# Experts packed into passes of 128 rows, with the rows stationary in four column tiles

## The chip, the cores and the metric

One core of a Trainium2 chip. The metric is the device time of one execution in microseconds (us), the median of three runs. Everything runs in float32 where nothing else is said.

## What is computed

A two-layer encoder trunk over 1024 tokens of width 1024. Each layer is a mixing part (attention and pooling) and then a mixture of 32 experts of which each token uses two. The change is in the second part, which the reference writes so (cut):

```python
D_MODEL, SEQ, DEPTH, N_EXPERTS, TOP_K, D_FF_EXPERT = 1024, 1024, 2, 32, 2, 256
# per token: an expert group, then the two best of its 8 experts, with a gate for each
xs = hf[slot_tok]                      # rows of the normed input, sorted by expert
def expert_block(args):
    xb, e = args
    return (jax.nn.silu(xb @ w_gate[e]) * (xb @ w_up[e])) @ w_down[e]
y = zeros.at[slot_tok].add(ys * slot_w[:, None])   # back to the tokens, times the gate
```

`w_gate` and `w_up` are 1024 x 256 per expert, `w_down` is 256 x 1024, so an expert has three matrices of 1 MB each, and a layer 96 of them.

## The kernel before

Every layer runs through four stages on all engines, with a barrier between them: phase 1 (norm, one projection, attention inputs), phase 2 (attention, output projection, routing logits), phase 3 (the experts), and an overflow stage, which does blocks only if an expert has more than `CAP` = 96 tokens. In these runs it has none to do. At the start of phase 1 of the next layer, and at the end of the program, the two rows that phase 3 wrote per token are read back from `y_dram` and added with their gates.

Phase 3 first ranks the tokens within each expert (`route`, `rank_tokens`). It then takes the 32 experts one after the other, each with up to 96 rows. For one expert:

- DVE builds a one-hot matrix `OH` (L1552) from the ranks; TensorE multiplies it with `cols` (`slot_ids`, L896) and DVE turns the result into two row numbers per slot, one for reading and one for writing (L1557, L1559).
- POOL gathers the 96 rows from `h_dram` into `G` with an indirect DMA (L598). An empty slot reads row 0, and its write is skipped.
- TensorE turns the rows into the banks `PA` and `PB` (`turn_rows`, L904); ACT and DVE copy them to `gT` (L1111, L1180).
- TensorE multiplies (`up_matmuls`, L911): the weights are the stationary operand, 128 x 128 at a time, and the 96 turned rows are moving. Gate and up are two banks, `GATE` and `UP`, already with the hidden index on the partitions.
- ACT takes SiLU (L1118) and DVE the product `hh` (L1579).
- TensorE multiplies down (`down_matmuls`, L918): `hh` is stationary, the weights move 512 columns at a time. ACT and DVE copy the result to `Y` (L1122, L1584), and POOL scatters it to `y_dram` (L604).

TensorE's order is written by hand: gate and up of expert e, slot ids of e+2, turning of e+1, down of e. Each float32 matmul appears in the trace as two matmul records, each with its weight load; a transpose is one.

The weights of an expert go into one of four slots of 24 KB per partition (`slot`, used in turn; the last expert has a fifth). The SP queue issues the three loads (`load_expert`, L592) once the slot's last user has finished `down`; experts 0, 2 and 3 are loaded during phase 2. The loads of the next layer's `w_in` go into the same region at the end of phase 3: three groups of rows, after the down of experts 28, 29 and 31 (L1865).

Other lines that appear in rows: L753 (`scores`) multiplies 64 partitions against 512 columns; its eight records are four on partitions 0 to 63 (two halves of one attention map) and then four on partitions 64 to 127 (the next map). L756 does the same with 96 partitions. L788 (`values_mla`) has 64 stationary columns and writes two heads in turn, into partitions 0 to 63 and 64 to 127. L775 is the same kind of product at the full width of 128. L766 and L809 are transposes. L656 is the first projection of phase 1.

Of the kernel before, what the change touches and what calls it, by code (L numbers as in the profile page):

```python
# [31 lines left out]
P = 128  # L32
SEQ = 1024
# [30 lines left out]
NLOG = NG + NE  # L64
OOB = 4096
# [38 lines left out]
class Counts:  # L104
# [22 lines left out]
    def loop(self, eng, key, first, end, by=1):  # L127
# [19 lines left out]
        'ta': 153,  # L147
        'tb': 153,
# [15 lines left out]
        'oh': 34,  # L164
        'g0': 17,
        'g1': 17,
        'w0': 24,
        'w1': 24,
        'w2': 24,
        'w3': 21,  # L170
        'w4': 3,
        'h': 32,
        'ya': 32,
        'yb': 32,
# [4 lines left out]
         'ta': 153,  # L179
         'mine': 153,  # L180
# [8 lines left out]
         'gf': 32,  # L189
         'dn': 32,  # L190
         'yf': 32,
         'small': 1},
 'dve': {'phase': 20,
         'step': 405,
         'tb': 153,
         'mine': 153,
# [16 lines left out]
         'ids': 34,  # L213
         'silu': 32,
         'up': 32,
         'dn': 32,
         'yf': 32,
# [9 lines left out]
          'ids': 34,  # L227
          'ya': 32,
          'yb': 32,
          's0': 16,  # L230
          's1': 16,
          'g0': 17,
          'g1': 17},
# [9 lines left out]
        'dn': 32,  # L243
        'xc': 8,
        'pv': 48,
        'g1': 17,
# [14 lines left out]
        'p3': {'ta': 4,  # L261
               'tb': 4,
               'oh': 4,
               'g0': 2,
               'g1': 2,
               'w0': 3,
               'w1': 3,
               'w2': 3,
               'w3': 3,
               'h': 4,  # L270
               'ya': 4,
               'yb': 4}},
 'act': {'p1': {'ta': 8, 'mine': 8, 'x': 2, 'pf': 10, 'qst': 2},
         'p2': {'ta': 22, 'mine': 22, 'biased': 16, 'max': 8, 'xup': 4},
         'p3': {'ta': 4, 'mine': 4, 'gf': 4, 'dn': 4, 'yf': 4}},
# [21 lines left out]
         'p3': {'step': 4,  # L297
                'tb': 4,
                'mine': 4,
                'ids': 4,  # L300
                'silu': 4,
                'up': 4,
                'dn': 4,
                'yf': 4}},
 'pool': {'p1': {'var': 6},
          'p2': {'var': 2},
          'p3': {'ids': 4,
                 'ya': 4,
                 'yb': 4,
                 's0': 2,  # L310
                 's1': 2,
                 'g0': 2,
                 'g1': 2}},
# [8 lines left out]
        'p3': {'dn': 4}}}  # L322


def program(nc, x, w_in, w_uq, w_ukv, pool_w, w_out, w_router, w_gate, w_up, w_down,
# [8 lines left out]
    with ctx, nc.allow_low_precision(reason="whole numbers below 2**24 become indices"):  # L334
# [31 lines left out]
        class Lay:  # L366
# [56 lines left out]
        gT = L.take(KD, CAP)  # L423
        sg, hh = L.take(2, CAP), L.take(2, CAP)
        Y = L.take(2, D)
        iota = L.take(SEQ + CAP)
        rank = L.take(NE + 2, NT)
# [5 lines left out]
        eids = L.take(4, 2).bitcast(U32)  # L433
        OH = work[:, L.at:L.at + NT * CAP].bitcast(BF16).rearrange("p (r t s) -> p r t s", r=2, t=NT)
        L.at += NT * CAP
        n = (NE + 2) * NT * 3 // 2
        cols = work[:, L.at:L.at + n].bitcast(BF16).rearrange("p (e t c) -> p e t c", e=NE + 2, t=NT)
        L.at += n
# [4 lines left out]
        c_x = [flat(wreg, i * D, (D,)) for i in range(NT)]  # L443
# [13 lines left out]
        GATE, UP = (PS[:, b * HALF:b * HALF + 2 * CAP].rearrange("p (f s) -> p f s", f=2) for b in range(2))  # L457
        DN = PS[0:CAP, SEQ:2 * SEQ]
        IDS = [PS[0:CAP, (4 + r) * HALF:(4 + r) * HALF + 3] for r in range(2)]
# [13 lines left out]
            "onehot_ready", "ids_full", "ids_ready", "gathered0", "gathered1", "gate_full", "up_full", "silu_ready",  # L473
            "h_ready", "down_full", "y_free", "ya_ready", "yb_ready", "scattered0", "scattered1",
            "w0_loaded", "w1_loaded", "w2_loaded", "w3_loaded", "w4_loaded",
            "x_combined", "x2_loaded", "cur_loaded", "held_loaded", "cy_loaded", "cx_half", "cx_ready", "cx_stored",
            "o_w", "o_onehot", "o_ids", "o_conv", "o_g", "o_t", "o_ev", "o_gu", "o_silu", "o_h", "o_dn", "o_y",
            "o_s", "o_free"]
        s = namedtuple("Semaphores", names)(*[sem(name) for name in names])
        wload = [s.w0_loaded, s.w1_loaded, s.w2_loaded, s.w3_loaded, s.w4_loaded]  # L480
# [14 lines left out]
        def steady(eng):  # L495

            eng.sem_inc(s.carried, 1)
# [25 lines left out]
        def overflow_tensor(pe, layer, ready, up_matmuls, down_matmuls):  # L523
            with further_blocks(pe, layer, ready, ((s.o_ids, 1), (s.o_t, 1), (s.o_gu, 1), (s.o_dn, 1))) as (e, c, b):
                pe.wait_ge(s.o_onehot, b + 1)
                for i in range(NT):
                    t = pe.matmul(IDS[0], OH[:, 0, i, :], cols[:, e, i, :], start=(i == 0), stop=(i == NT - 1))
# [9 lines left out]
                up_matmuls(slot[3][:, 0:KD * FF], GATE)  # L537
                up_matmuls(slot[3][:, KD * FF:2 * KD * FF], UP).then_inc(s.o_gu, 1)
                pe.wait_ge(s.o_h, b + 1)
                down_matmuls(slot[3][:, 2 * KD * FF:]).then_inc(s.o_dn, 1)  # L540

        def overflow_scalar(act, layer, ready):
            with further_blocks(act, layer, ready, ((s.o_silu, 1),)) as (e, c, b):
                act.wait_ge(s.o_gu, b + 1)
                act.activation(sg[:, :, :], GATE, ACT.Silu).then_inc(s.o_silu, 1)

        def overflow_vector(dve, layer, ready):
            raised = ((s.o_onehot, 1), (s.o_conv, 2), (s.o_ev, 2), (s.o_h, 1), (s.o_y, 2))
            with further_blocks(dve, layer, ready, raised) as (e, c, b):
                dve.tensor_tensor(OH[:, 0, :, :], iota[:, bass.ds((c + 1) * CAP, CAP)].unsqueeze(1).broadcast_to([P, NT, CAP]),  # L550
# [14 lines left out]
                for half in range(2):  # L565
                    dve.tensor_copy(Y[0:CAP, 0, half * HALF:(half + 1) * HALF],
                                    DN[:, half * HALF:(half + 1) * HALF]).then_inc(s.o_y, 1)

# [1439 lines left out]
```

## Time and profile before

| | |
|---|---|
| median of three runs | 2482.52 us (2482.31 to 2486.16) |
| the profiled execution | 2483.97 us, span 2482.1 us |
| TensorE busy | 2202.3 us, 89% |
| DVE, ACT, POOL busy | 1103.0, 558.9, 344.7 us |
| expert loop of the first layer | 825.0 to 1206.2 us |
| gate and up records (L911) | 4096, down records (L918) 512 |
| weight loads | 192 of 1024 KB |

A busy TensorE is not TensorE at its peak, since matmuls are pipelined and their ends are modelled; the distance from one start to the next is the better measure. The granted clock is the share of full speed (2.4 GHz) that TensorE was given. The DMA share is the mean busy share of the core's 16 DMA engines.

### The profile page before, as it was taken

What the parts mean: (1) busy time and instruction counts of PE and PEld (TensorE: products, weight loads), DVE (VectorE), ACT (ScalarE), POOL (GpSimd) and SP (SyncE); (2) the same over time, 40 slices, a digit from 0 to 9 for tenths busy, and PEclk for the clock granted to TensorE, in tenths of its full rate; (3) what the DMA queues carried; (4) which work ended last, traced back from release to release, by engine and by line L of the source; (5) the groups of instructions that cost most, each with busy time, mean ns of one, the idle gap of its engine ahead of it and who ended that gap; (6) DMA issues with size and microseconds to landing.
All of it is one profiled execution on the core that took longest, in us unless ns stands there. A gap on an engine that the chain in (4) does not pass through costs nothing.

```text
span 2482.1 us, 35487 instructions
## 1 busy us (share of the span) xinstructions
PE 2202.3 (89%) x12472; PEld 1485.6 (60%) x12472; DVE 1103.0 (44%) x2103; ACT 558.9 (23%) x1034; POOL 344.7 (14%) x243
## 2 busy tenths in 40 slices
PE   6999959999998799999488998699999979999991
PEld 3544525666655688888354554356656648888881
DVE  3454447766665322222134453566666652222223
ACT  1111113443433111111011111243433421111110
POOL 1121133000000111111002121500000001111110
PEclk9999969999999899999799999699999989999996
DMA  5101031211113788887521110421111157888875
GB/s 217 43 38 38 34 144 54 99 52 51 60 58 145 277 324 321 312 326 276 191 102 51 76 59 32 146 86 52 60 58 61 49 202 291 325 310 320 323 248 221
DMA packets 91905, 380.42 MB, mean 153 GB/s; under 512 B 12848, under 2 KB 14000, under 8 KB 73392
## 3 DMA queue, kind: packets, MB, share of 16 engines
q1 hardware_dynamic: 72432, 314.49, 34.3%
q0 software_dynamic: 14784, 43.53, 5.3%
q10 hardware_dynamic: 4608, 21.37, 2.1%
q8 instruction: 44, 0.72, 0.1%
q14 instruction: 37, 0.30, 0.0%
HBM read 324.83 MB, written 62.91 MB: 156 GB/s over the span
## 4 chain that ended last, share of the span: by engine, by line
issue 57%; PE 31%; POOL 7%; DMA 2%; DVE 1%; POOLq 1%; SPq 0%; ACT 0%; DVEq 0%; ACTq 0%
PE PS L911 19%; PE PS L918 9%; POOL st L1635 4%; PE PA L904 1%; PE PB L904 1%; POOL wreg L1657 1%; DMA work<-y_dram 1%; POOL wreg L1646 1%; PE PS L896 1%; POOL put L1658 1%; DMA y_dram<-work 0%; POOLq L502 0%; DMA work<-h_dram,work 0%; DVE wreg L1593 0%; DMA q_dram<-work 0%
## 5 line engine op out<-in xcount | busy, mean ns | idle before, releaser
L1635 POOL TENSOR_TENSOR st<-st,cst 128x4 f32<-128x4 f32 (+3 forms) x80 | 149.8, 1872 | 1381.8 <-DVE st L1392 497.0
L1180 DVE COPY work<-PB 128x512 f32<-128x512 f32 (+1 forms) x250 | 161.3, 645 | 269.6 <-PE PB L690 107.4
L911 PEld LDWEIGHTS PS<-work,wreg 128*128 128x128 f32 x2176 | 252.8, 195 | 18.6 <-issue 18.6
L911 PE MATMUL PS<-work,wreg 128*128 128x96 f32 x2176 | 252.4, 278 | 1.8 <-DVE work L1180 1.8
L646 PE MATMUL PS<-wreg 128*128 128x512 f32 (+2 forms) x640 | 241.2, 530 | 2.4 <-ACT wreg L987 2.4
L911 PEld LDWEIGHTS PS<-work,qreg 128*128 128x128 f32 x1920 | 219.1, 192 | 15.2 <-issue 15.2
L827 PE MATMUL PS<-wreg,work 128*128 128x512 f32 x512 | 227.5, 598 | 0.7
L911 PE MATMUL PS<-work,qreg 128*128 128x96 f32 x1920 | 218.4, 275 | 0.0
L1364 DVE CUSTOM_DVE_ANT_0 work<-PS,wreg 128x1024 f32<-128x1024 f32 x128 | 152.5, 1220 | 99.3 <-PE PS L753 97.6
L1055 ACT ACTIVATE work<-work,mn 128x1024 f32<-128x1024 f32 x128 | 146.8, 1147 | 201.5 <-DVE mn L1364 199.7
L1579 DVE TENSOR_TENSOR work<-work,PS 128x192 f32<-128x192 f32 x64 | 22.7, 354 | 367.8 <-PE PS L911 367.8
L646 PEld LDWEIGHTS PS<-wreg 128*128 128x128 f32 x640 | 119.9, 192 | 105.3 <-issue 90.6
L646 PE MATMUL PS<-wreg,work 128*128 128x512 f32 (+2 forms) x480 | 181.4, 531 | 0.0
L827 PEld LDWEIGHTS PS<-wreg,work 128*128 128x128 f32 x512 | 94.8, 190 | 122.1 <-issue 118.7
L775 PEld LDWEIGHTS PS<-qreg,work 128*128 128x128 f32 x1024 | 120.3, 192 | 42.1 <-issue 40.8
L646 PEld LDWEIGHTS PS<-wreg,work 128*128 128x128 f32 x480 | 90.1, 193 | 76.5 <-issue 65.5
L775 PE MATMUL PS<-qreg,work 128*128 128x128 f32 x1024 | 128.4, 278 | 6.5 <-ACT work L1064 6.4
L598 POOL DMA_INDIRECT work<-h_dram,work x68 | 65.8, 968 | 447.7 <-DVE work L1559 447.0
L1584 DVE COPY work<-PS 96x512 f32<-96x512 f32 x64 | 44.0, 688 | 184.2 <-PE PS L918 184.2
L918 PE MATMUL PS<-wreg,work 128*96 128x512 f32 x272 | 122.4, 592 | 0.0
L918 PE MATMUL PS<-qreg,work 128*96 128x512 f32 x240 | 108.0, 592 | 0.0
L1059 ACT ACTIVATE work<-PS,mn 128x1024 f32<-128x1024 f32 x64 | 71.3, 1114 | 162.3 <-DVE mn L1367 162.3
(192 smaller groups left out, 2809.8 us busy)
## 6 DMA issues: line engine op xcount, KB each, us to landing
wreg<-in_w_gate SPq DMA_DIRECT2D x34, 1024.0 KB, 4.9
wreg<-in_w_up SPq DMA_DIRECT2D x34, 1024.0 KB, 7.8
wreg<-in_w_down SPq DMA_DIRECT2D x34, 1024.0 KB, 10.3
qreg<-in_w_gate SPq DMA_DIRECT2D x30, 1024.0 KB, 4.9
qreg<-in_w_up SPq DMA_DIRECT2D x30, 1024.0 KB, 7.8
qreg<-in_w_down SPq DMA_DIRECT2D x30, 1024.0 KB, 10.5
out<-work SPq DMA_DIRECT2D x32, 512.0 KB, 2.6
wreg<-in_alibi SPq DMA_DIRECT2D x16, 1024.0 KB, 5.6
```

The costliest lines, as they stand in the source:

```text
L598: return pool.indirect_dma_start(out=G[0:CAP, r, :], out_offset=None, in_=h_dram[:, :], in_offset=bass.IndirectOffsetOnAxis(ap=eids[0:CAP, ...
L646: t = pe.matmul(PS[:, c * HALF:c * HALF + w], hT1[odd][:, k, :], win[:, k, c0:c0 + w], start=(k == 0), stop=(k == KD - 1))
L775: t = pe.matmul(OD[:, u, :], AT[0][:, k, :], V[:, k, u * DV:(u + 1) * DV], start=(k == 0), stop=(k == NT - 1))
L827: t = pe.matmul(OUT[half], catT[:, k, :], wo[:, k, half * HALF:(half + 1) * HALF], start=(k == 0), stop=(k == 5))
L904: t = pe.transpose(bank[:, k * CAP:(k + 1) * CAP], G[0:CAP, r, k0 + k:D:KD], ident[0:CAP, 0:CAP])
L911: t = pe.matmul(bank[:, f, :], w[:, k * FF + f * P:k * FF + (f + 1) * P], gT[:, k, :], start=(k == 0), stop=(k == KD - 1))
L918: t = pe.matmul(DN[:, half * HALF:(half + 1) * HALF], hh[:, f, :], w[:, f * D + half * HALF:f * D + (half + 1) * HALF], start=(f == 0), st ...
L1055: act.activation(E[:, m % 4, :], SC[:, m % 2, :], ACT.Exp, scale=-1.0, bias=mn[:, m:m + 1], accum_out=rs[:, m:m + 1]).then_inc(s.exp_done, 1)
L1059: act.activation(E[:, m % 4, :], S[m % 2], ACT.Exp, bias=mn[:, m:m + 1], accum_out=rs[:, m:m + 1]).then_inc(s.exp_done, 1)
L1180: t = dve.tensor_copy(dst, src)
L1364: dve.tensor_tensor_reduce(SC[:, m % 2, :], S[m % 2], bias[:, u, :], 1.0, 3.0e38, ALU.add, ALU.min, mn[:, m:m + 1]).then_inc(s.biased, 1)
L1635: pool.tensor_tensor(st[:, 2, c0:c0 + w], st[:, 1, c0:c0 + w], cst[:, K_NH:K_NH + w], ALU.pow).then_inc(s.rstd_ready, 1)
```

## The change

Four experts are packed into three passes of 128 rows. Pass 0 holds the 96 slots of expert 0 and the first 32 of expert 1; pass 1 the other 64 of expert 1 and the first 64 of expert 2; pass 2 the 96 of expert 3 and the last 32 of expert 2. The 128 rows are four bands of 32, and each band belongs to one expert.

In gate and up and in down, the turned rows are now the stationary operand, 32 columns (one band) at a time, and the weights move past them, 512 columns at a time. Each band's result goes to its own 32 partitions of the same bank, so that the four bands are column tiles of the array. Gate and up share one bank `GU` (256 columns each). As the hidden values now have the rows on the partitions, `turn_hidden` transposes them (two transposes a pass) and DVE copies them to `hT`. TensorE's order is: gate and up of pass p, down of pass p-1, slot ids of pass p+3, the hidden transposes of p, turning of the rows of p+2. `gT` is doubled.

A slot is freed in two parts: gate and up are loaded again when the last pass that uses them has done its gate and up (`gu_full`), down when the last pass has done its down (`down_full`). The fourth expert of a group has two slots in turn. The one-hots are 128 wide, built by two operations; the ids take the second number by a bitwise operation, and a gather now skips empty slots. In the diff, after TensorE's functions come the loop bodies of DVE, POOL and SP. The next layer's `w_in` rows are all issued before the last pass has ended, and the tiles read back at the end of the program sit at another place.

```diff
+PASSES = (((0, 0, CAP, 0), (1, CAP, P, 0)),
+          ((1, 0, 64, P - CAP), (2, 64, P, 0)),
+          ((3, 0, CAP, 0), (2, CAP, P, 64)))
+NPASS = len(PASSES) * NE // GRP
...
-                for f in range(2):
-                    for k in range(KD):
-                        t = pe.matmul(bank[:, f, :], w[:, k * FF + f * P:k * FF + (f + 1) * P], gT[:, k, :],
-                                      start=(k == 0), stop=(k == KD - 1))
...
+            def gate_up(t, g, r, later):
+                evacuated(ta, later)
+                evacuated(tb, later)
+                for x in ((0, 1), (2,), (3,))[t]:
+                    pe.wait_ge(gu_loaded[home(x, g)], gul[home(x, g)].next(2))
+                for k in range(KD):
+                    for b in range(P // BAND):
+                        rows = slice(b * BAND, (b + 1) * BAND)
+                        m = pe.matmul(GU[rows, :].rearrange("p (m n) -> p m n", m=2), gT[r][:, k, rows],
+                                      gate_up_of(home(expert_in(t, b), g))[:, :, k, :],
+                                      start=(k == 0), stop=(k == KD - 1))
+                m.then_inc(s.gu_full, 1)
+
+            def down(t, g):
+                pe.wait_ge(s.th_kept, thk.next())
+                pe.wait_ge(s.ya_ready, ya.next())
+                pe.wait_ge(s.yb_ready, yb.next())
...
+                for half in range(2):
+                    ns = slice(half * HALF, (half + 1) * HALF)
+                    for f in range(2):
+                        for b in range(P // BAND):
+                            rows = slice(b * BAND, (b + 1) * BAND)
+                            m = pe.matmul(DN[rows, ns], hT[:, f, rows], down_of(home(expert_in(t, b), g))[:, f, ns],
+                                          start=(f == 0), stop=(f == 1))
+                m.then_inc(s.down_full, 1)
...
+                def body(j, first, last):
+                    for p in range(6):
+                        t, g, r = p % 3, p // 3, p % 2
+                        gate_up(t, g, r, int(not (last and p == 5)))
+                        if not (first and p == 0):
+                            down((t + 2) % 3, (p + 5) % 6 // 3)
+                        if not (last and p >= 3):
+                            slot_ids(j * 2 + (g + 1), t, 1 - r)
+                        turn_hidden()
+                        if not (last and p >= 4):
+                            turn_rows(r)
...
+                    for p in range(6):
+                        t, g, r = p % 3, p // 3, p % 2
+                        if not (last and p >= 2):
+                            onehot(j * 2 + (p + 4) // 3, (p + 4) % 3, r)
                         dve.wait_ge(s.silu_ready, silu.next())
+                        dve.tensor_tensor(hh, sg, GU[:, FF:2 * FF], ALU.mult).then_inc(s.hm_ready, 1)
+                        if not (first and p == 0):
+                            keep_y(1 - r)
+                        if not (last and p >= 3):
+                            slot_ids(t, (p + 3) % 6)
+                        dve.wait_ge(s.th_full, thf.next())
+                        dve.tensor_copy(hT, TH).then_inc(s.th_kept, 1)
+                        if not (last and p >= 4):
+                            keep_rows(r)
...
+                    for p in range(6):
+                        r = p % 2
+                        if not (first and p == 0):
+                            scatter((p + 5) % 6, 1 - r)
+                            if not (first and p == 1):
+                                freed(r)
+                        if not (last and p >= 3):
+                            gather((p + 3) % 6, 1 - r)
...
+                def group(e, g, first, no_fourth):
+                    used(s.gu_full, guf.next())
+                    gu_next(e + 4, 0)
+                    if not first:
+                        used(s.down_full, dn.next())
+                        dn_next(e + 2, 2)
+                        dn_next(e + 7, 3 + g)
+                    used(s.gu_full, guf.next())
+                    gu_next(e + 5, 1)
+                    used(s.down_full, dn.next())
+                    dn_next(e + 4, 0)
+                    used(s.gu_full, guf.next())
+                    gu_next(e + 6, 2)
+                    if not no_fourth:
+                        gu_next(e + 11, 4 - g)
+                    used(s.down_full, dn.next())
+                    dn_next(e + 5, 1)
```

## Rows read from the trace of the kernel before

**Rows 1.** The page: the span, TensorE's share, DMA by slices

```profile
span 2482.1 us, 35487 instructions
PE 2202.3 (89%) x12472; PEld 1485.6 (60%) x12472; DVE 1103.0 (44%) x2103; ACT 558.9 (23%) x1034; POOL 344.7 (14%) x243
DMA  5101031211113788887521110421111157888875
```

**Rows 2.** Busy time by stretches; last come granted clock, DMA share, GB/s

```profile
900.00:1137.00 237.00, 237.00 (x1767) 194.94 (x1766) 54.02 (x121) 34.20 (x65) 38.12 (x41) 1.00 0.87 320
...
20.00:30.00 10.00, 10.00 (x22) 5.12 (x23) 1.88 (x6) 0.00 (x0) 0.00 (x0) 1.00 1.01 422
...
1246.00:1250.00 4.00, 3.40 (x6) 1.95 (x7) 2.33 (x8) 0.67 (x2) 0.00 (x0) 0.50 0.96 367
```

**Rows 3.** The chain that ended last, 990 to 1020: start, us, what

```profile
1001.75 3.44 PE PS L918 x8
1005.19 7.12 PE PS L911 x64
1012.31 0.32 PE PS L896 x8
1012.63 0.51 PE PA L904 x4
1013.13 0.45 PE PB L904 x4
```

**Rows 4.** Who waited for whom, 900 to 1137: total, times, longest

```profile
POOL work L598 <- DVE work L1559: 123.1, 20, 6.2
DVE work L1579 <- PE PS L911: 112.7, 20, 5.6
```

**Rows 5.** Timeline of TensorE: the first layer's expert loop begins and ends

```profile
825.01 1.38 PE L911 MATMUL PS<-work,wreg 128*128 128x96 f32 x5 [0.91 <-DVE work L1180]
...
1202.64 3.60 PE L918 MATMUL PS<-wreg,work 128*96 128x512 f32 x8
```

**Rows 6.** Timeline of TensorE: tiled and untiled matmuls, with the record after them

```profile
400.12 1.97 PE L788 MATMUL PS<-work,qreg 128*64 128x128 f32 x32 [1.12 <-DVE work L1180]
402.02 0.66 PE L766 MATMUL PB<-cst,work 128*128 128x128 f32 x4
...
405.54 1.99 PE L753 MATMUL PS<-qreg,wreg 64*128 64x512 f32 x8
407.47 0.66 PE L809 MATMUL PA<-cst,work 128*128 128x128 f32 x4
...
1603.50 2.05 PE L775 MATMUL PS<-qreg,work 128*128 128x128 f32 x16
```

**Rows 7.** DMA queues, 900 to 1137: packets, MB, share of 16 engines

```profile
q1 hardware_dynamic: 11210, 63.00, 71.0%
q0 software_dynamic: 4480, 12.86, 16.3%
```

**Rows 8.** DMA issues of the whole page: median us from issue to landing

```profile
qreg<-in_w_gate SPq DMA_DIRECT2D x30, 1024.0 KB, 4.9
...
qreg<-in_w_down SPq DMA_DIRECT2D x30, 1024.0 KB, 10.5
...
work<-h_dram,work POOLq DMA_INDIRECT x68, 4.3
```

**Rows 9.** DMA issues around each layer's last scatter, the same columns

```profile
y_dram<-work POOLq DMA_INDIRECT x1, 8.2
...
y_dram<-work POOLq DMA_INDIRECT x1, 3.6
```

**Rows 10.** Groups of instructions, 900 to 1137: busy us, mean ns

```profile
L1552 DVE TENSOR_TENSOR work<-work 128x768 bf16<-128x768 f32 x21 | 19.8, 944 | 0.0
...
L1584 DVE COPY work<-PS 96x512 f32<-96x512 f32 x20 | 13.8, 688 | 57.6 <-PE PS L918 57.6
...
L1118 ACT ACTIVATE work<-PS 128x192 f32<-128x192 f32 x20 | 6.6, 330 | 52.8 <-PE PS L911 52.8
```

**Rows 11.** Timeline of TensorE and its weight loads at the start of layer 2

```profile
1243.88 1.11 PE L639 MATMUL PB<-cst,work 128*128 128x128 f32 x4 [37.64 <-DVE work L1236]
...
1247.61 0.34 PEld L656 LDWEIGHTS PS<-wreg,work 128*128 128x128 f32 x1 [0.52 <-issue]
...
1250.75 0.19 PEld L656 LDWEIGHTS PS<-wreg,work 128*128 128x128 f32 x1 [0.24 <-issue]
```

More of the change, by code:

```diff
@@ L163 @@
         'mask': 1,
[L164 to L174, printed above, removed]
+        'oh': 24,
+        'g0': 12,
+        'g1': 12,
+        'gu0': 16,
+        'gu1': 16,
+        'gu2': 16,
+        'gu3': 8,
+        'gu4': 8,
+        'dn0': 8,
+        'dn1': 8,
+        'dn2': 8,
+        'dn3': 4,
+        'dn4': 4,
+        'hm': 24,
+        'thk': 24,
+        'idr': 24,
+        'ya': 24,
+        'yb': 24,
         'wrs': 1,
@@ L212 @@
          'rank': 1,
[L213 to L217, printed above, removed]
+         'ids': 24,
+         'silu': 24,
+         'th': 24,
+         'dn': 24,
+         'yf': 24,
          'out': 16,
@@ L226 @@
           'inv': 4,
[L227 to L233, printed above, removed]
+          'ids': 24,
+          'ya': 24,
+          'yb': 24,
+          's0': 12,
+          's1': 12},
  'sp': {'phase': 20,
@@ L441, in program @@
         assert L.at <= WORK, L.at
-        c_x = [flat(wreg, i * D, (D,)) for i in range(NT)]
+        c_x = [flat(wreg, 2 * SLOT + i * D if i < SLOT // D else (i - SLOT // D) * D, (D,)) for i in range(NT)]
         RING = 6
@@ L945, in phase3 @@
-                with n.loop(pe, "p3", 0, NE // 4 - 1) as j:
-                    body(j, False)
-                body(NE // 4 - 1, True)
-                gth[1].next()
+                slot_ids(0, 2, 0)
+                turn_rows(1)
+                def body(j, first, last):
[9 more added lines that the diff above has]
+                            turn_rows(r)
@@ L950, in _ @@
+                body(0, True, False)
+                with n.loop(pe, "p3", 1, NPASS // 6 - 1) as j:
+                    body(j, False, False)
+                body(NPASS // 6 - 1, False, True)
+                down(2, 1)
+                idr.next()
             pe.wait_ge(s.consts_loaded, 22)
@@ L1629, in _ @@
             sct = [n.on(scattered[r], f"s{r}", 16) for r in range(2)]
-            gth = [n.on(gathered[r], f"g{r}", 16) for r in range(2)]
             def rsqrt(c0, w):
@@ L1856, in phase2, with used, load_next, load_rows @@
                 steady(sp)
-            def load_next(layer, before):
-                sp.dma_start(cur[:, :], small[layer]).then_inc(s.cur_loaded, 16)
-                for ks, used in (((0, 1), before[0]), ((2, 3, 4), before[1]), ((5, 6, 7), before[3])):
-                    sp.wait_ge(s.down_full, used)
-                    steady(sp)
+            def used(sem, v):
+                sp.wait_ge(sem, v)
+                steady(sp)
+            def load_next(layer, gu_used, dn_used):
+                def load_rows(*ks):
@@ L1867, in phase3 @@
+                load_rows(4, 5)
             def phase3(layer):
                 sp.dma_start(iota, slots_iota).then_inc(s.iota_loaded, 16)
-                load_expert(sp, layer, 1, 1, wload[1])
-                sp.wait_ge(gathered[1], gth.next())
-                steady(sp)
-                gth.next(NE // 2)
-                load_expert(sp, layer, NE - 1, 4, wload[4])
-                def body(j, last):
-                    for q in range(3 if last else 4):
-                        sp.wait_ge(s.down_full, dn.next())
-                        steady(sp)
-                        load_expert(sp, layer, j * 4 + q, q, wload[q])
@@ L1881, in phase3, with gu_next, dn_next @@
-                with n.loop(sp, "p3", 1, NE // 4 - 1) as j:
-                    body(j, False)
-                body(NE // 4 - 1, True)
+                load_expert(sp, layer, 1, 1, gu_loaded[1], dn_loaded[1])
+                used(gathered[1], gth.next())
+                gth.next(NPASS // 2 - 1)
+                load_expert(sp, layer, 3, 4, gu_loaded[4], dn_loaded[4])
+                def gu_next(e, q):
+                    load_gate_up(sp, layer, e, q, gu_loaded[q])
+                def dn_next(e, q):
+                    load_down(sp, layer, e, q, dn_loaded[q])
@@ new lines, in phase3 @@
+                group(0, 0, True, False)
+                group(GRP, 1, False, False)
+                with n.loop(sp, "p3", 1, NE // (2 * GRP) - 1) as j:
+                    group(j * (2 * GRP), 0, False, False)
+                    group(j * (2 * GRP) + GRP, 1, False, False)
+                group(NE - 2 * GRP, 0, False, True)
+                used(s.down_full, dn.next())
+                dn_next(NE - 2, 2)
+                dn_used = dn.last(), dn.next(), dn.next()
+                gu_used = guf.next(), guf.next(), guf.next()
```

437 lines of the change are left out of this document (239 added, 198 removed).

## The prediction

> **What bounds the kernel now.** Read the page first: TensorE is busy 89% of the span, and the DMA row has two humps of 7 to 8 tenths, one per layer, where the experts run [rows 1]. The stretch table narrows that: from 900 to 1137 us, inside the first layer's expert loop, TensorE is busy 237.0 of 237.0 us at full granted clock, while the DMA engines are busy 0.87 of the time at 320 GB/s [rows 2]. The chain of waits then says it outright: in this stretch it never leaves TensorE. One expert is 3.44 (down) + 7.12 (gate and up) + 0.32 (slot ids) + 0.51 + 0.45 (turning the next rows) = 11.84 us [rows 3]. The table of waits shows the same from the other side: POOL waits for DVE's ids, DVE for the matmuls of L911, so nobody is late but TensorE [rows 4]. The loop runs from 825.01 to 1206.24 [rows 5], 381.2 us = 32 x 11.84 + 2.3 for filling; the second layer repeats it. So two resources matter here: TensorE's matmul time, and behind it a DMA stream with 13% of slack.
>
> **What the change does to TensorE.** Gate and up take 64 records per expert, since each float32 matmul leaves two. They go at 7.12/64 = 0.111 us each for 96 moving columns, hardly less than the 128-column ones [rows 3, 6]: the weight load of 128 columns sets that pace. Down goes at 3.44/8 = 0.430 us for 512 columns. Four experts cost 4 x 11.84 = 47.4 us.
>
> After: three passes per four experts. In each, gate and up are 8 k-steps x 4 bands, two records each, 512 moving columns, 32 columns of rows stationary; down is 2 halves x 2 f x 4 bands likewise. That is 64 + 32 = 96 records of 0.430 us if one goes at a time, and 24 steps of 0.430 if the four bands go side by side. Everything hangs on which.
>
> The trace has no stretch of four tiles, but two of two. L788 writes two 64-column tiles in turn: 32 records of 128 moving columns begin at 400.12, and the next matmul begins at 402.02, 1.90 us or 0.059 each; L775, full width with the same 128 columns, takes (2.05 - 0.28 for the last one's length)/15 = 0.118 each [rows 6]. Two columns of tiles work at once and each keeps its pace. L753 is the sharper row: its 8 records are four on one half of the partitions, then four on the other. They end for the next matmul after 407.47 - 405.54 = 1.93 us, which is 4 x 0.430 + 0.21 [rows 6]. The second four did not wait for the first four to start. The Trainium skill (TensorE: Matmul & The Clock Gate, Part 3, "The mechanism") says that matmuls start and end strictly in program order. By that rule L753 would take 7 x 0.430 = 3.0 us, so this trace disagrees, and I weigh the rule below as a rival only.
>
> So I take 0.430 per step of four. Bounds: nothing lower, as one tile's own stream needs it; 1.72 if nothing overlaps. The 0.2 that L753 and L788 show beyond their steps is what a tiled stretch costs going in and out; gate_up and down follow each other, so it is paid once a pass. A pass is 24 x 0.430 = 10.32, + 0.20, + 0.32 ids, + 0.23 for two hidden transposes (half of PB's 0.45), + 0.96 for turning the rows = 12.03; I take 12.1. Four experts: 36.3 against 47.4.
>
> **What DMA can give.** In the 237 us (20.0 experts) queue 1 moved 63.00 MB in 71.0% and queue 0, the gathers and scatters, filled 16.3% [rows 7]. Weights cost 168/20 = 8.41 us per expert (374 GB/s), rows 1.93 us for 96 gathered and on average 64 scattered (2048 over 32), 12.1 ns a row. After the change a gather skips empty slots, so a group of four moves 256 + 256 rows: 6.2 us. Its weights are 12.58 MB: 33.6 us at 374 GB/s, 29.8 at the 422 GB/s of 20 to 30 us, where the engines were never idle [rows 2]. A group thus needs 36.0 to 39.8 us. I take 38.5, nearer the slow end because that end is from this loop, and less than it because each burst before starts from idle engines. So DMA becomes the bound, by 2.2 us a group.
>
> Does the slot plan let it run without gaps? A unit is 1 MB, (38.5 - 6.2)/12 = 2.69 us, and rows take 2.07 a pass. SP issues 2 units after gate_up of pass 0 (next group's first), 2 after the down that follows, 2 + 1 in pass 1, 4 + 1 in pass 2. The tightest need is expert e+5: issued 6.9 us into pass 1, wanted at the next pass 0, two passes less 6.9 us away. That leaves 17 us, room for its own 2 units and some 3 queued before it. A unit from issue to landing costs 4.9 us alone and 10.5 as the third [rows 8], so the plan can keep the engines fed. In the first group only 2 and 3 units are issued in passes that could take (12.1 - 2.07)/2.69 = 3.73: idle 1.73 + 0.73 units = 6.6 us.
>
> **The sum.** The first gate_up waits for one more turning, one more id set and wider one-hots: 0.96 + 0.32 + 0.3 later, 826.6. The weights needed before the last group are 76 units from 833.5 on: 833.5 + 6.6 + 76 x 2.69 + 21 x 2.07 + 2 of latency = 1090. TensorE alone would be there at 826.6 + 21 x 12.1 = 1080.7, so DMA is later by 9. The last group, without ids and mostly without turning: 11.7 + 10.7 + 10.7 + 4.4 for the last down with its copy = 37.5. End 1127.5 against 1206.2: 78.7 saved per layer. The first layer's last scatter took 8.2 us beside three loads of the next w_in, the second's 3.6 without them [rows 9]; these loads now go out before the last pass, some 3 us saved. The profiled execution took 2484.0 (span 2482.1), 1.5 above the median. 2484.0 - 2 x 78.7 - 3 = 2323.6, less 1.5 = **2322**.
>
> **Costed at nothing.** DVE per pass: one-hot 0.944 x 4/3 = 1.26, the product about 0.4, the copy of Y 0.69, some 0.75 for five small operations on ids, 0.4 for the hidden copy, 0.69 for the rows (the small ones estimated from those by their columns) [rows 10]: 4.2 of 12.1. SiLU (0.33) and product end 1 us after gate_up, under down's 3.44; without that cover a pass is 1 us longer (24 a layer). The hidden copy is done 1.4 us after the ids, under gate_up's 6.9. TensorE's new wait before slot ids is for ids a pass old. POOL waits for the scatter before last, issued a pass ago, and behind it stands the gather for three passes on, needed a pass later against 4.3 us to landing; if it were late, rows would be turned late and the next gate_up stands behind them. On SP an expert's gate and up wait behind a down load in order, at most one down, 3.6 us. The extra one-hot sits behind the last keep and is due a pass on. If DMA holds TensorE up for over 2 us in one place its clock may fall: after the 37 us pause before layer 2 the granted clock was 0.50 for 4 us, and loads were idle 0.52 us between each other instead of 0.24 [rows 2, 11]. TensorE has that 2.2 us slack per group to lose, so I add nothing.
>
> **Rivals.**
> A, the forecast: four side by side, DMA sets the pace. With the bounds: TensorE-bound 2 x 88 + 3 less gives 2303; at 39.8 a group 2 x 71 + 3 gives 2337, and a few stalls reach 2360. Chance 0.66.
> B, four streams together are slower than two: each tile reads its own 512 columns. The rows show two without loss and nothing of four. A step of 0.56 makes the pass 1.8 + 24 x 0.56 = 15.2 and the last group 47, ending at 1193: 13 saved a layer, 2453. Break-even is a pass of 15.8, a step of 0.58. The Trainium skill (same page, "Measured speedup vs the span model") has four row tiles at 3.07 times and three column tiles at 2.38 times; by 3.07 the step would be 0.56. Chance 0.10.
> C, DMA stays at 320 GB/s with its gaps, because slots are freed too late: a group moves 14.7 MB, 45.9 us; each of the seven then saves 1.5 and the last 10: 20 a layer, about 2440. Against it: parts of slots are freed earlier than before. Chance 0.08.
> D, slower: records start strictly in order. The two of one band follow each other, so only neighbours of different bands overlap, a step is 0.86, a pass 22.4, a layer 826.6 + 21 x 22.4 + 68 = 1365, 159 more: 2800. It decides as soon as the step passes 0.58. L753 speaks against it, but that was tiles by rows, and L788's pairs fit both. This is the time that the page's rule of strict order would give. Chance 0.12.
> E, no overlap: a pass 43, about 3800. L788 excludes it for two tiles. Chance 0.02. Another 0.02 for no change.
>
> Within 0.2% (5 us) is no change, about what can be told here. Faster: A, B, C = 0.84, less 0.01; same 0.03; slower 0.14. The likeliest case's own range is 2300 to 2360; to hold 8 in 10 it must reach over C and B, to 2460.
>
> **What would show it.** Right: in the expert loop the matmuls of gate_up take about 6.9 us per pass and of down 3.4, the DMA row stands at 9 and near 370 GB/s or more, the passes are near 12.8 us with TensorE waiting for in_w_gate or in_w_up once per group, and the loop is near 301 us. Wrong: gate_up at 9 (B) or 13.8 (D); DMA slices below 9 while TensorE waits (C); or a wait of hidden transposes on DVE. A slow spell of the clock in these waits would make the forecast too low.

## The result

The changed kernel takes 2301.3 us (median of four runs, 2299.3 to 2304.2) against 2482.4: 0.927 of the time before, 95% interval 0.9254 to 0.9286. The forecast was 2322 with a range of 2300 to 2460. The direction held, and so did the step on which the forecast rests, four tiles side by side. The bound that I named for the new kernel, DMA, did not hold (run e6 below), and the time lies at the fast edge of the range, 21 us below the point and 1.3 us inside. In a second comparison, on another chip, the changed kernel took 2301.9 us, 0.9272 (0.9259 to 0.9285).

The profiled execution took 2300.5 us, span 2298.7. First the page of the changed kernel, the rows that answer to [rows 1] and the one of GB/s:

```profile
span 2298.7 us, 34310 instructions
PE 2016.4 (88%) x12264; PEld 1065.6 (46%) x12264; DVE 1113.5 (48%) x2181; ACT 526.0 (23%) x970; POOL 323.2 (14%) x207
DMA  6101031211111379999721110403211115899995
GB/s 234 46 28 55 27 128 56 92 56 66 62 55 55 156 294 399 393 406 365 263 95 50 75 58 37 156 19 110 70 58 55 63 38 221 334 397 397 387 362 235
```

Both humps of the DMA row are shorter and stand at 9. The stretch table of the changed kernel, 900 to 1080 us, inside the first expert loop, against the first row of [rows 2]:

```profile
900.00:1080.00 180.00, 176.94 (x1690) 64.59 (x1686) 56.31 (x146) 23.36 (x45) 31.75 (x29) 1.00 1.00 400
```

TensorE is now idle 3 of 180 us, and the mean DMA share is 1.00 at 400 GB/s, before 0.87 at 320. It is a mean: a short stretch can still lie below it, as this one, at whose start SP issues four loads:

```profile
928.50:931.50 3.00, 3.00 (x32) 0.69 (x24) 0.42 (x1) 0.11 (x1) 0.00 (x0) 1.00 0.78 254
```

The chain of waits of the changed kernel, 930 to 1020 us (start, us, what), against [rows 3]. L967 is gate and up, L983 down, L956 the turning of rows, and the first line is a gather on its way:

```profile
934.57 9.68 DMA work<-h_dram,work
...
944.37 0.71 PE PA L956 x4
945.07 0.45 PE PB L956 x4
945.52 7.00 PE PS L967 x64
952.52 3.43 PE PS L983 x32
...
956.52 0.44 PE PA L956 x4
956.96 0.45 PE PB L956 x4
957.42 7.00 PE PS L967 x64
```

64 records of gate and up take 7.00 us and 32 of down 3.43. One at a time they would take 27.5 and 13.8. A pass is 957.42 - 945.52 = 11.90 us (forecast 12.1). The next two lines of L967 stand at 981.80 and 993.70, so three passes from one gather wait to the next take 981.80 - 945.52 = 36.28 us instead of 3 x 11.90 = 35.7. What TensorE waited for, 900 to 1080, from its table of waits (total, times, longest):

```profile
PE PA L956 <- DMA work<-h_dram,work: 3.1, 5, 1.4
```

It is the gathered rows, once per group of four experts, and never a weight. Two lines of the timeline show the loop's begin and end, to set beside [rows 5], and two lines of the DMA view, 900 to 1080, answer to [rows 7], one more to the gather in [rows 8]:

```profile
825.54 7.50 PE L967 MATMUL PS<-wreg,work 128*32 128x512 f32 x64
...
1112.80 3.64 PE L983 MATMUL PS<-qreg,work 128*32 128x512 f32 x32 [0.78 <-DVE work L1680]
```

```profile
q1 hardware_dynamic: 11030, 61.66, 85.4%
q0 software_dynamic: 4320, 10.12, 14.3%
...
work<-h_dram,work POOLq DMA_INDIRECT x14, 9.3
```

The loop is 825.54 to 1116.44, 290.9 us instead of 381.2. The weights run at 61.66 MB in 153.7 us, 401 GB/s instead of 374, and gathers and scatters at 393 instead of 333. But a gather now lands 9.3 us after its issue; it was 4.3.

Where the 183.4 us came from, by starts and ends in the two timelines: layer 1 up to the loop's end 1206.2 - 1116.4 = 89.8, from there to the end of the second loop 91.3 (its loop ends at 2251.0, before at 2432.1), and 2.3 in the tail.

### The profile page after: what moved, and what is told of

Same layout as the page of the kernel before. It is cut to its first block, busy times and chain, and to the rows that moved or that the text cites. A ratio compares the mean times of both kernels' runs of the same rounds, so it can differ in the third digit from the quotient of the medians.

```text
span 2298.7 us, 34310 instructions
## 1 busy us (share of the span) xinstructions
PE 2016.4 (88%) x12264; PEld 1065.6 (46%) x12264; DVE 1113.5 (48%) x2181; ACT 526.0 (23%) x970; POOL 323.2 (14%) x207
## 4 chain that ended last, share of the span: by engine, by line
issue 63%; PE 19%; DMA 8%; POOL 7%; DVE 2%; POOLq 1%; SPq 0%; ACT 0%; PEldq 0%; DVEq 0%; ACTq 0%
PE PS L967 11%; DMA work<-h_dram,work 6%; PE PS L983 5%; POOL st L1736 5%; DMA work<-y_dram 1%; POOL wreg L1758 1%; POOL wreg L1747 1%; PE PA L956 1%; POOL put L1759 1%; PE PB L956 1%; DVE work L1653 0%; POOLq L532 0%; DMA y_dram<-work 0%; PE PS L990 0%; DMA q_dram<-work 0%
## 5 line engine op out<-in xcount | busy, mean ns | idle before, releaser
L967 PE MATMUL PS<-wreg,work 128*32 128x512 f32 x1920 | 284.0, 597 | 0.0
L967 PE MATMUL PS<-qreg,work 128*32 128x512 f32 x1152 | 226.0, 594 | 0.0
L967 PEld LDWEIGHTS PS<-wreg,work 128*32 128x32 f32 x1920 | 75.1, 110 | 174.1 <-issue 169.5
L1674 DVE TENSOR_TENSOR work<-work,PS 128x256 f32<-128x256 f32 x48 | 20.2, 421 | 269.9 <-ACT work L1194 269.9
L983 PE MATMUL PS<-wreg,work 128*32 128x512 f32 x960 | 144.4, 592 | 0.0
L695 PEld LDWEIGHTS PS<-wreg,work 128*128 128x128 f32 x480 | 91.3, 196 | 78.2 <-issue 67.1
L983 PE MATMUL PS<-qreg,work 128*32 128x512 f32 x576 | 115.4, 592 | 1.6 <-DVE work L1680 1.6
L651 POOL DMA_INDIRECT y_dram<-work x48 | 48.2, 1005 | 459.2 <-DVE work L1653 252.1
L1133 ACT COPY work<-PA 128x512 f32<-128x512 f32 x144 | 83.0, 576 | 64.0 <-PE PA L815 43.3
L1653 DVE COPY work<-PS 128x512 f32<-128x512 f32 x48 | 33.2, 692 | 127.0 <-PE PS L983 127.0
## 6 DMA issues: line engine op xcount, KB each, us to landing
qreg<-in_w_up SPq DMA_DIRECT2D x24, 1024.0 KB, 13.8
```

The source lines that it names most:

```text
L651: return pool.indirect_dma_start(out=y_dram[:, :], out_offset=bass.IndirectOffsetOnAxis(ap=eids[0:n, q, 1:2], axis=0), in_=Y[0:n, r, :], i ...
L695: t = pe.matmul(PS[:, c * HALF:c * HALF + w], hT1[odd][:, k, :], win[:, k, c0:c0 + w], start=(k == 0), stop=(k == KD - 1))
L967: m = pe.matmul(GU[rows, :].rearrange("p (m n) -> p m n", m=2), gT[r][:, k, rows], gate_up_of(home(expert_in(t, b), g))[:, :, k, :], start ...
L983: m = pe.matmul(DN[rows, ns], hT[:, f, rows], down_of(home(expert_in(t, b), g))[:, f, ns], start=(f == 0), stop=(f == 1))
L1133: act.copy(dst[:, 0:4, :], PA[:, :].rearrange("p (k t) -> p k t", k=4)).then_inc(s.ta_free, 1)
```

## The experiments

All are edits of the changed kernel. Times are medians; a ratio is against the kernel before, on the same chip, with its 95% interval. e1, e2 and e8 are one run each, e4 is two. e6 and e10 leave out half of the `w_down` that the loop loads, so they do not compute the same.

| run | what | us | ratio |
|---|---|---|---|
| changed, again | | 2301.9 | 0.9272 (0.9259 to 0.9285) |
| e1 | gate_up band by band | 3032.2 (one run) | |
| e2 | two k-steps a band | 2303.1 (one run) | |
| e8 | four k-steps a band | 2713.0 (one run) | |
| e3 | pass 1 in two tiles of 64 | 2306.0 | 0.9282 (0.9267 to 0.9298) |
| e9 | one expert a pass | 2513.9 | 1.0133 (1.0113 to 1.0153) |
| e4 | slots freed whole | 2556.3 | 1.0296 (1.0275 to 1.0317) |
| e5 | empty slots gathered | 2310.5 | 0.932 (0.930 to 0.934) |
| e6 | half of w_down not loaded | 2299.0 | 0.9262 (0.9248 to 0.9276) |
| e7 | gather first | 2294.1 | 0.9236 (0.9223 to 0.9249) |
| e10 | e7 and e6 together | 2286.0 | 0.9206 (0.9191 to 0.9222) |
| e12 | e7, w_down in 8 KB packets | 2289.9 | 0.9228 (0.9214 to 0.9242) |

**How the tiles work side by side: the order of issue (e1, e2, e8).**

```diff
-                for k in range(KD):
-                    for b in range(P // BAND):
+                for b in range(P // BAND):
+                    for k in range(KD):
```

> Gate and up of a pass are issued band by band: all 16 records of band 0, then of band 1, and so on; nothing else changes. Theory 1, each column tile is a stream of its own and later records may overtake earlier ones of another tile: with enough look-ahead gate_up stays near 6.9 us a pass and the kernel near 2301 us; if the look-ahead reaches two bands, about 13.8 us a pass and 2630. Theory 2, records start in program order and only neighbours overlap: 64 - 3 steps of 0.43, 26.2 us a pass, 48 passes times 19.3 more, about 3230 us.

It took 3032 us, between the theories. The timeline of e1 shows one pass, gate and up and then the first of down, and the start of the next:

```profile
907.09 21.31 PE L967 MATMUL PS<-wreg,work 128*32 128x512 f32 x61
927.81 0.63 PE L983 MATMUL PS<-wreg,work 128*32 128x512 f32 x3
928.24 0.59 PE L967 MATMUL PS<-wreg,work 128*32 128x512 f32 x1
...
934.50 10.95 PE L967 MATMUL PS<-wreg,work 128*32 128x512 f32 x29
944.86 0.62 PE L967 MATMUL PS<-qreg,work 128*32 128x512 f32 x1
```

From the first gate_up to the first down are 20.72 us, 48 steps of 0.430 where full overlap has 16 and none has 64. Four bands of 16 records start 12 steps after one another: a band overlaps with the next by four records. In the second pass `qreg`, the other region of weights, appears with the third band, 944.86 - 934.50 = 10.36 us or 24 steps after the first. The third line shows the overtaking itself: a record of gate and up begins at 928.24, after three records of down, which stand behind it in the program, began at 927.81. e2 and e8 test the number four.

```diff
-                for k in range(KD):
-                    for b in range(P // BAND):
+                for k, b in [(2 * k2 + i, b) for k2 in range(KD // 2) for b in range(P // BAND) for i in range(2)]:
+                    for _ in range(1):
```

> Gate and up take two k-steps of one band, then of the next band, so that four records of a band stand together (13 records from one of a band's groups to the next). Theory 1 (own stream per tile, look-ahead of at least some 12 records): 6.9 us a pass, 2301 us. Theory 2 (strict order, neighbours overlap): of each four only the last overlaps with the next band, 0.75 x 64 x 0.43 = 20.6 us a pass, about 2960 us.

2303 us in its one run: four records of a band together cost nothing. e8 is the same edit with four k-steps (`4 * k4 + i`, `range(KD // 4)`, `range(4)`), eight records together.

> Gate and up take four k-steps of one band, then of the next: eight records of a band stand together. After the runs with four together (no loss) and sixteen together (neighbouring bands overlap by exactly four records). Theory 1, records are handed to the tiles in order, and a tile takes at most four: each group of eight starts 4 steps after the one before, 8 x 4 = 32 steps or 13.7 us from gate_up's start to down's, 48 x 6.9 more, about 2630 us. Theory 2, the look-ahead is a total of some number of records between 16 and 64: near 2301 us or a value that is not 4 steps a group.

The timeline of e8 shows the start of a pass whose bands 0 and 1 read `wreg` and bands 2 and 3 `qreg`:

```profile
907.64 4.08 PE L967 MATMUL PS<-wreg,work 128*32 128x512 f32 x13
911.14 0.62 PE L967 MATMUL PS<-qreg,work 128*32 128x512 f32 x1
911.56 0.59 PE L967 MATMUL PS<-wreg,work 128*32 128x512 f32 x1
...
914.63 0.62 PE L967 MATMUL PS<-wreg,work 128*32 128x512 f32 x1
```

The third group begins 3.50 us after the first and the fifth 3.49 after the third, 8 steps each, so the eight groups do start four steps after one another. The chain of e8 gives the whole pass, from gate_up to the next gate_up, 20.67 us:

```profile
907.71 14.49 PE PS L967 x61
...
923.49 3.43 PE PS L983 x23
...
928.38 6.64 PE PS L967 x26
```

My 2630 missed the tail: the last band's down is also four steps late, so a pass has 32 + 8 + 4 = 44 steps, 18.9 us, plus 1.6 for the rest: 20.5. For e1 it is 48 + 8 + 4 = 60, 25.8 + 1.6 = 27.4, and its next gate_up stands 27.41 us after 907.09. One account fits all four orders of issue: records are handed out in program order, and a tile takes up to four, the running one with them; the fifth of the same tile holds up everything behind it. It is worked out from the starts; no view shows the hand-out itself. The rule of strict order that the prediction weighed from the Trainium skill (TensorE: Matmul & The Clock Gate, Part 3, "The mechanism") is not what these runs show: tiles overtake each other, but only by that much. By strict order e2 would have taken about 2960 us; it took 2303.

**Does the number of tiles set the step (e3)?**

```diff
-                    for b in range(P // BAND):
-                        rows = slice(b * BAND, (b + 1) * BAND)
+                    for b in ((0, 2) if t == 1 else range(P // BAND)):
+                        rows = slice(b * BAND, (b + (2 if t == 1 else 1)) * BAND)
```

(in gate_up and in down)

> Pass 1, whose experts hold 64 rows each, uses two column tiles of 64 instead of four of 32, in gate_up and down: half the records, each still 512 moving columns. Theory 1, a step lasts as long as one tile's own 512 columns whatever the number of tiles: no change, 2301 us (2295 to 2305). Theory 2, four streams together run slower than two (by the supply of moving columns or by the number of instructions): passes 1 get shorter than passes 0 and 2, 16 of 48 passes by some tenths of a us, 2290 or less.

No gain. It took 2306, and the interval of its ratio overlaps that of the changed kernel. Its chain of waits holds a pass of each kind, with half the records in the first:

```profile
911.73 7.02 PE PS L967 x32
918.75 3.57 PE PS L983 x32
...
923.77 7.00 PE PS L967 x64
```

7.02 us in two tiles, 7.00 in four. (The down that follows is that of the pass before, so it still has 32 records.) Four streams are no slower than two: rival B is out. The Trainium skill (same page, "Measured speedup vs the span model") has 3.07 times for four row tiles, which as an estimate would have made the 7.00 into 64 x 0.430 / 3.07 = 9.0 us; here four column tiles in a long stream give the full four.

**The packing against the swap of operands (e9).** `PASSES` holds one expert a pass, all loops run over eight passes instead of six, and loads keep the two-part release.

```diff
-PASSES = (((0, 0, CAP, 0), (1, CAP, P, 0)),
-          ((1, 0, 64, P - CAP), (2, 64, P, 0)),
-          ((3, 0, CAP, 0), (2, CAP, P, 64)))
+PASSES = (((0, 0, P, 0),), ((1, 0, P, 0),), ((2, 0, P, 0),), ((3, 0, P, 0),))
```

> One expert a pass (its 128 slots in four column tiles), 32 passes a layer instead of 24: the swap of stationary and moving operand and the two-part slots stay, only the packing is undone. Theory 1, the gain is the packing alone, since a pass costs 11.9 us whichever experts it holds and one expert cost 11.84 before: loop 32 x 11.9 = 381 us, total 2475 to 2485, the same as before the change. Theory 2, the swap itself is faster (four tiles at once against one): clearly under 2475 us.

2514 us, 1.3% slower than the kernel before, where theory 1 had 2475 to 2485. Its chain, its table of waits, 840 to 1200 us, and one stretch:

```profile
911.32 7.00 PE PS L783 x64
...
923.22 7.00 PE PS L783 x64
```

```profile
PE PA L772 <- DMA work<-h_dram,work: 9.8, 7, 2.4
```

```profile
1198.90:1201.00 2.10, 2.10 (x13) 0.60 (x16) 0.69 (x1) 0.19 (x1) 0.00 (x0) 0.50 1.01 396
```

A pass is 923.22 - 911.32 = 11.90 us, as expected. Of the 31 us over 2482, late gathers in the two expert loops make 18.8 (9.8 and 9.0); each loop also has one wait of 2.5 us whose cause the profile does not show, and behind the longest wait for a gather here, 2.4 us, the granted clock is 0.50. So the swap gains nothing: four column tiles at 0.430 a step need for one expert what one full-width array needed, 11.84. What it gives is that a pass may hold parts of two experts, and three passes in place of four are the gain.

**The two-part release (e4).** Gate and up of an expert are loaded together with its down, after its last down.

```diff
-                    gu_next(e + 4, 0)
                     if not first:
                         used(s.down_full, dn.next())
+                        gu_next(e + 2, 2)
                         dn_next(e + 2, 2)
+                        gu_next(e + 7, 3 + g)
                         dn_next(e + 7, 3 + g)
                     used(s.gu_full, guf.next())
-                    gu_next(e + 5, 1)
                     used(s.down_full, dn.next())
+                    gu_next(e + 4, 0)
                     dn_next(e + 4, 0)
...
```

> A slot is freed as a whole, all three matrices of an expert are loaded only after the down of the last pass that uses it. Theory 1, the two-part release is what lets the loads run without gaps: expert e+2 is then loaded after the first gate_up of its own group and wanted at the next one, so TensorE waits once a group for some 6 to 10 us on in_w_gate and in_w_up; DMA share under 0.9, group 43 to 46 us, 2400 to 2460 us. Theory 2, the packing is all and there is enough room: near 2301 us.

2556 us, slower than the kernel before, and past my range. The chain of e4, and its stretch from 922.4 to 925.4 us:

```profile
902.85 7.00 PE PS L967 x64
...
913.97 8.34 DMA wreg<-in_w_up
...
922.44 9.25 PE PS L967 x64
...
935.91 7.99 DMA qreg<-in_w_up
...
944.03 8.70 PE PS L967 x64
```

```profile
922.40:925.40 3.00, 2.96 (x16) 0.90 (x20) 0.00 (x0) 0.00 (x0) 0.00 (x0) 0.50 0.81 328
```

TensorE waits twice a group (expert e+5 is late too), 102.8 us in 14 waits of the layer. Behind the wait that ends at 922.4 the granted clock is 0.50 (1.2 of 2.4 GHz), and the gate_up takes 9.25 us instead of 7.00; the fourteen behind such waits take 8.37 to 9.38. A group is 54.8 us (next L967 at 957.63) instead of 36.3. In this order of loads the two-part release is worth more than the whole change, 255 us against 181.

**TensorE, bandwidth or the gather (e5, e6, e7, e10).** My forecast had DMA as the bound. The trace has its mean share at 1.00, yet TensorE waits for gathers only.

```diff
-                dve.tensor_scalar(eids[:, q, 0:1], eids[:, q, 1:2], OOB | SEQ - 1, None, ALU.bitwise_and).then_inc(s.ids_ready, 1)
+                dve.tensor_scalar(eids[:, q, 0:1], eids[:, q, 1:2], SEQ - 1, None, ALU.bitwise_and).then_inc(s.ids_ready, 1)
```

> Empty slots read row 0 again, as before the change (128 rows more per group of four experts, 0.52 MB). Theory 1, DMA sets the pace at 400 GB/s: 1.3 us more a group, 7 groups, 2 layers, 18 us more, 2319 us. Theory 2, TensorE sets the pace (3 x 11.9 = 35.7 of the 36.3 us a group) and only the latency of one gather shows: under 5 us more.

9 us more, between the two. From its table of waits, 900 to 1080, where the changed kernel had 3.1 us:

```profile
PE PA L956 <- DMA work<-h_dram,work: 6.7, 5, 1.8
```

The gathers are later; still nothing waits for weights.

```diff
                 def dn_next(e, q):
-                    load_down(sp, layer, e, q, dn_loaded[q])
+                    sp.dma_start(down_of(q)[:, 0:1, :], w_down[layer, e][0:P].rearrange("(k p) n -> p k n", p=P)).then_inc(dn_loaded[q], 16)
```

> Leaves out half of each w_down that is loaded inside the expert loop (the other half keeps the rows of an earlier expert): 2.1 MB less of 14.7 a group. Theory 1, DMA is the bound: TensorE then never waits, group 35.7 us instead of 36.3, 8 to 10 us less, 2292 us, and the gathers land in about 5 us instead of 9.3. Theory 2, the late gather has a cause other than the load on DMA: no change, 2301 us.

14% of the bytes gone, and 2 us of the time; the interval of the ratio overlaps that of the changed kernel, so this is no gain that can be told from noise. The stretch table of e6, its table of waits and its line of the weight queue, all 900 to 1080:

```profile
900.00:1080.00 180.00, 177.37 (x1694) 64.80 (x1690) 56.32 (x146) 23.33 (x45) 33.38 (x30) 1.00 0.89 344
```

```profile
PE PA L956 <- DMA work<-h_dram,work: 2.6, 5, 1.3
```

```profile
q1 hardware_dynamic: 8584, 51.67, 74.2%
```

The DMA share falls to 0.89 and the wait stays. Bandwidth was not what held the changed kernel; the late gather was (its median latency fell only to 7.9 us). That it is late because it is issued behind the burst of four gate and up loads is my reading, and not shown. If the gather is the limit, it should help to issue it earlier:

```diff
                     for p in range(6):
                         r = p % 2
+                        if not (last and p >= 3):
+                            gather((p + 3) % 6, 1 - r)
                         if not (first and p == 0):
                             scatter((p + 5) % 6, 1 - r)
                             if not (first and p == 1):
                                 freed(r)
-                        if not (last and p >= 3):
-                            gather((p + 3) % 6, 1 - r)
```

> POOL issues the gather of pass p+3 before the scatter of pass p-1 instead of after it, some 1.3 us earlier. Theory 1, DMA's bandwidth is the bound and the late gather is only where it shows: the wait moves to another gather or to in_w_gate, 2301 us within 3. Theory 2, the gather's latency is the bound and the engines have room: the wait of 0.6 to 1.6 us a group goes, 8 to 10 us less, 2292 us.

7 us less, and the interval of the ratio lies below that of the changed kernel. The chain of e7, 826 to 1117 us, runs through TensorE alone, at 11.89 us a pass, up to the eighteenth gate_up; then, in two groups, a weight load is late:

```profile
1002.37 7.00 PE PS L967 x64
...
1014.26 7.05 PE PS L967 x64
...
1022.04 17.06 DMA wreg<-in_w_up
1039.23 7.07 PE PS L967 x64
...
1051.20 7.05 PE PS L967 x64
```

Here DMA begins to be the bound: it needs about 36.3 us a group (14.7 MB at the 404 GB/s of this run), TensorE 35.7. The difference seems to be taken out of the loads' lead for eighteen passes, and shows as 2.0 us of waiting in the first layer, 2.8 in the second. So both theories of e7 had a part. Fewer bytes must matter now:

> The gather is issued first, and half of each w_down loaded inside the loop is left out (the other half keeps the rows of an earlier expert). Theory 1, with the gather first TensorE is the bound but for the 1 us or so that it still waits on in_w_up in each layer: 2290 to 2294 us. Theory 2, DMA still holds the loop back in a way that the waits do not show: 2285 us or less.

2286 us, 8 less than e7 where e6 alone gave 2; it lies just above the 2285 of theory 2. The edit is e7's and e6's. Its stretch from 900 to 1080 has no idle time of TensorE at all:

```profile
900.00:1080.00 180.00, 180.00 (x1734) 65.70 (x1726) 55.62 (x146) 23.36 (x45) 30.39 (x30) 1.00 0.90 351
```

The 8 us from e7 to e10 are more than the 4.8 us of waits for weights in e7's loops: in the two profiles the loops differ by 5.4 us, near those waits, and the stretch between the loops by 2.2, whose cause was not settled.

**A faster version (e11, e12).** Last, gather first, with `w_down` laid out so that each partition reads one stretch of 8 KB. The hidden transposes take every second column to match.

```diff
-            sp.dma_start(down_of(q), w_down[layer, e].rearrange("(k p) n -> p k n", p=P)).then_inc(landed, 16)
+            sp.dma_start(down_of(q), w_down[layer, e].rearrange("(p k) n -> p k n", p=P)).then_inc(landed, 16)
...
-                    m = pe.transpose(TH[:, f, :], hh[:, f * P:(f + 1) * P], ident)
+                    m = pe.transpose(TH[:, f, :], hh[:, f:FF:2], ident)
```

> The changed kernel once more, unaltered, on the same chip as the next one: 2301 us (2298 to 2305), so that the gain of issuing the gather first can be read within one chip.

> Gather first, and each partition's part of w_down is one stretch of 8 KB instead of two of 4 KB (the hidden transposes take every second column to match). Theory 1, the loop is now within 0.6 us a group of both bounds, TensorE's 35.7 and DMA's 36.3: fewer packets can give DMA at most that, 2290 to 2294 us. Theory 2, the size of the packets matters more than the bytes: DMA gains several per cent, TensorE never waits, 2286 us as with half of w_down left out.

On one chip 2301.9 for the changed kernel and 2289.9 for this one, ratios 0.9272 and 0.9228 with intervals that don't meet: 12 us faster, the lowest median of all the kernels that leave nothing out, and at the lower edge of theory 1. The stretch table of e12, 900 to 1080:

```profile
900.00:1080.00 180.00, 180.00 (x1722) 66.49 (x1718) 55.64 (x146) 23.32 (x45) 30.38 (x30) 1.00 1.00 406
```

Both engines are full. How much of the 12 is the packets' is not certain: e7 and e12 ran on different chips, and the intervals of their ratios (0.9223 to 0.9249 and 0.9214 to 0.9242) overlap.

## Why the prediction was right, and where it was not

- **The step of four tiles, 0.430 us** (chance 0.66 with the rest of case A). Right: 7.00 / 16 = 0.44 with the entry, 3.43 / 8 = 0.43. The reading of L753 in [rows 6] was sound but luckier than I knew: its four records a tile are just the most that a tile takes, and e8 shows what eight would have done. The changed kernel puts two together.
- **The pass, 12.1 us.** Measured 11.90 where nothing waits, 36.28 / 3 = 12.1 with the late gather. The last group was forecast at 37.5 and took 1116.4 - 1078.7 = 37.7.
- **Rival D, strict order.** Not this kernel, and not the reason, as its rule would make e2 slow too. But e1 and e8 show that an order with longer runs of one band gets such times: 60 steps a pass are 3032 us. It is decided by the order of two loops.
- **DMA is the bound, with 38.5 us a group.** This step failed. TensorE set the pace, with one short wait a group for a gather; e6 took 14% of the bytes away and gained 2 us. The size was off too. In the stretch of share 1.00 the weights ran at 401 GB/s and the rows at 393, so 12.58 MB and 2.1 MB need 36.7 by these rates, and the observed group was 36.3, near my lower end of 36.0. I had taken a value near the slow end because its rate, 374 GB/s, came from this loop. But it came from a loop with a share of 0.87. In e6, at a share of 0.89, the weights run at 387 GB/s by the same working; that gaps in the queue cause the lower rate is likely and not shown. The last group began at 1078.7 instead of 1090.0, 11.3 us a layer; the two layers make 22.6 and so all of the 21 us. The loop took 290.9 us where I looked for 301, the pass 12.1 instead of 12.8. That the time is still in the range is owed to its fast end, which was worked out for a loop bound by TensorE: 2303, and 2301 was measured.
- **"Needed a pass later against 4.3 us to landing."** This also failed. The gather has only some 9.5 us from its issue (897.25) to the turning (906.7), because scatter and ids stand ahead of it, and its latency rose to 9.3 us with the queues full. It is the one wait that the changed kernel has. e7 moved the gather by 1.3 us and won 7.
- **TensorE would wait for in_w_gate or in_w_up once a group.** It waited once a group, but for a gather. Of the kernels with the two-part release, only e7 shows the wait that I named, in two groups of a layer.
- **The slot plan keeps the engines fed.** Right: DMA share 1.00, and e4 shows the cost without it, 255 us. Rival C's slow share did not occur, but its mechanism is e4's.
- **The clock.** No loss in the changed kernel: granted 1.00 from 900 to 1080, with waits of 1.4 us at the most. In e4 waits of 8 us did halve it, and in e9 one of 2.4 us; such pauses this kernel's loops do not have.
- **The 3 us of the earlier w_in loads.** From the first loop's end to the second's begin: 1206.2 to 2051.3 before, 1116.4 to 1957.9 after, 845.0 against 841.4: 3.6 less, which does not say which part gave it.

## What to carry to other kernels

When column or row tiles are to run side by side, issue them in turn: by these runs a tile held four records and no more, so runs of eight on one tile cost 2713 instead of 2303 us. When a stream of loads is about to become continuous, price it at the rate of a stretch with a DMA share near 1.00, and price the small transfers that others wait for at a latency that grows (here 4.3 to 9.3 us). A DMA share of 1.00 alone does not make DMA the bound: take bytes away (e6) and see what still waits.

## What the runs showed of the hardware that was not expected

- Four orders of issue fit a tile that holds at most four matmul records, handed out in program order: starts 4 steps apart for groups of eight, 12 for groups of sixteen, no loss for groups of four.
- Two tiles of 64 columns and four of 32 take the same time (7.02 and 7.00 us) for 512 moving columns each: the step belongs to the stream of one tile.
- The DMA engines moved 400 to 406 GB/s over 180 us at a share of 1.00. Divided by the queue's own share, weights ran at 401 GB/s there, at 387 with a share of 0.89 (e6) and at 374 with 0.87 (before).
- A gather of up to 128 slots takes 9.3 us (median) beside full queues, and still 7.9 when the share is 0.89.
